# A gated DeltaNet trunk: the doubling solve's level zero and the state decay on GpSimd, beta times v on ScalarE, a new order of the four instruction streams

## The diff under test

A is produced with its sign turned (the product with the decays takes a factor -1), so the masks become +1 and Sbf and the norm weight take the sign. `u_zero` moves from two VectorE products to two GpSimd selections by index. The multiplication of the fp32 state by its decay leaves `state` on VectorE (four fused operations) for one GpSimd product `decay`, and `state` becomes one addition. ScalarE scales v by beta as it reads PSUM (`vscale`, four activations), and copies only k to `ktv`. In the head onehot and sel are built at t = 4, PE waits for the constants after the cumulative sums, and the weights of groups 1 are issued in iterations 1 and 3. All four streams have a new order. On ScalarE the functions that are not Copy or Square come per window in this order now: four runs of Silu, three of Exp, one of Ln (Silu, Exp, Silu, Exp, Silu, Ln, Silu, Exp); before they came as Exp, Silu, Exp with Ln, Silu, Exp, Silu.

```diff
-                e.wait_ge(S("bv"), x + 1)
+                freed(e, ("tr", n, c))
...
-                act(ktv[:].rearrange("p a b -> p (a b)"), gbank(("tr", n, c)).bitcast(BF16)[:, 0:768],
-                    AF.Copy).then_inc(gfree(("tr", n, c)), 1)
+                act(ktv[:].rearrange("p a b -> p (a b)"), gbank(("tr", n, c)).bitcast(BF16)[:, 0:256],
+                    AF.Copy).then_inc(S("ktv"), 1)
+
+            def vscale(n, c):
+                e.wait_ge(S("tr_mm"), 2 * n + c + 1)
+                if n >= 1:
+                    e.wait_ge(S("v_mm"), 2 * (n - 1) + c + 1)
+                pr = gbank(("tr", n, c)).bitcast(BF16)
+                for h in range(4):
+                    col = 4 * grp(n) + h
+                    i = act(bv[:, 4 * c + h, :], pr[:, (2 + h) * 128:(3 + h) * 128], AF.Copy,
+                            scale=beta[:, chk(n, c), col:col + 1])
+                i.then_inc(gfree(("tr", n, c)), 1)
...
-                    AF.Copy).then_inc(S("sbf"), 1)
+                    AF.Copy, scale=-1.0).then_inc(S("sbf"), 1)
...
-                i = tt(AQ[n % 2][:, 4 * c + 2 * kh:4 * c + 2 * kh + 2].rearrange("p a b c -> p a (b c)"),
-                       ex[x % 2][:].rearrange("p (a b) -> p a b", a=2),
-                       kkb.unsqueeze(1).to_broadcast([128, 2, 256]), ALU.mult)
+                i = stt(AQ[n % 2][:, 4 * c + 2 * kh:4 * c + 2 * kh + 2].rearrange("p a b c -> p a (b c)"),
+                        kkb.unsqueeze(1).to_broadcast([128, 2, 256]), -1.0,
+                        ex[x % 2][:].rearrange("p (a b) -> p a b", a=2), ALU.mult, ALU.mult)
                 i.then_inc(gfree(("kk", n, c)) if kh else S("aq"), 1)
-
-            def u_zero(n):
-
-                e.wait_ge(S("ueven"), n + 1)
-                freed(e, ("kk", n, 1))
-                Uo = U[n % 2][:, :, 1:128:2]
-                tt(Uo, AQ[n % 2][:, :, 0, 1:128:2], nm0[:].unsqueeze(1).to_broadcast([128, 8, 64]),
-                   ALU.mult).then_inc(S("u0a"), 1)
-                e.wait_ge(S("u0a"), n + 1)
-                tt(Uo, Uo, ident[:, 1:128:2].unsqueeze(1).to_broadcast([128, 8, 64]), ALU.add).then_inc(S("u0"), 1)
...
+                e.wait_ge(S("decayed"), rrc(x + 1))
+                fs = St[:].rearrange("p a b -> p (a b)")
+                tt(fs, fs, pbank(R1), ALU.add).then_inc(S("st"), 1)
...
-            stt(fl(nbeg), fl(beta), -1.0, f2(eg), ALU.mult, ALU.mult)
-            e.wait_ge(S("const_ready"), 1)
+            tt(fl(nbeg), fl(beta), f2(eg), ALU.mult).then_inc(S("gates"), 1)
+            e.wait_ge(S("gc"), 5)
...
+            def u_zero(n):
+                freed(e, ("kk", n, 1))
+                Uo = U[n % 2][:, :, 1:128:2]
+                if n > 1:
+                    e.wait_ge(S("v_mm"), 2 * (n - 1))
+                e.affine_select(out=Uo, in_=AQ[n % 2][:, :, 0, 1:128:2], pattern=[[0, 8], [-2, 64]],
+                                compare_op=ALU.is_equal, fill=0.0, base=0, channel_multiplier=1).then_inc(S("u0a"), 1)
+                e.wait_ge(S("u0a"), n + 1)
+                e.affine_select(out=Uo, in_=Uo, pattern=[[0, 8], [-2, 64]], compare_op=ALU.not_equal, fill=1.0,
+                                base=-1, channel_multiplier=1).then_inc(S("u0"), 1)
...
-            def vscale(n, c):
-                freed(e, ("tr", n, c))
-                if n >= 1:
-                    e.wait_ge(S("v_mm"), 2 * (n - 1) + c + 1)
-                for h in range(4):
-                    i = e.tensor_scalar(out=bv[:, 4 * c + h, :], in0=ktv[:, 2 + h, :],
-                                        scalar1=beta[:, chk(n, c), 4 * grp(n) + h:4 * grp(n) + h + 1], scalar2=0.0,
-                                        op0=ALU.mult, op1=ALU.add)
-                i.then_inc(S("bv"), 1)
...
+            def decay(n, c):
+                x = 2 * n + c
+                if n % 8 == 0 and c == 0:
+                    return
+                e.wait_ge(S("st"), x)
+                e.wait_ge(S("sbf"), x)
+                col = 4 * grp(n)
+                e.tensor_tensor(out=St[:], in0=St[:],
+                                in1=sdec[:, chk(n, c), col:col + 4].unsqueeze(2).to_broadcast([128, 4, 128]),
+                                op=ALU.mult).then_inc(S("decayed"), 1)
...
-                if s == 0 or s == 2:
+                if s == 1 or s == 2:
                     for i in range(8):
-                        weights(1 + s // 2, i)
-                if s == 0 or s == 5 or s == 10:
+                        weights(s, i)
+                g = {3: 1, 5: 2, 10: 3}.get(s)
+                if g:
                     for p in range(4):
-                        gate_weights(1 + s // 5, p)
+                        gate_weights(g, p)
...
+                if t == 4:
+                    for kh in range(2):
+                        put(onehot[kh][:], 0.0)
+                        for a in range(3):
+                            o2 = onehot[kh][:].rearrange("p (a b) -> p a b", a=2)
+                            pick(o2, o2, [[-1, 2], [0, 256]], NE, 1.0, -(32 * a + 2 * kh), 1)
+                    put(sel[:], 0.0)
+                    for a in range(3):
+                        pick(sel[:], sel[:], [[-1, 8], [0, 128]], NE, 1.0, -(32 * a + 4), 1)
+                if 5 <= t < 8:
+                    level_mask(t - 4)
                 if t >= 8:
...
-            for kh in range(2):
-                put(onehot[kh][:], 0.0)
-                for a in range(3):
-                    o2 = onehot[kh][:].rearrange("p (a b) -> p a b", a=2)
-                    pick(o2, o2, [[-1, 2], [0, 256]], NE, 1.0, -(32 * a + 2 * kh), 1)
-            put(sel[:], 0.0)
-            for a in range(3):
-                pick(sel[:], sel[:], [[-1, 8], [0, 128]], NE, 1.0, -(32 * a + 4), 1)
```

More of the change, by code:

```diff
@@ L106, in build_program @@
         Mb = gb_("Mb", [128, 8, 128], BF16)
-        ktv = gb_("ktv", [128, 6, 128], BF16)
+        ktv = gb_("ktv", [128, 2, 128], BF16)
         bv = gb_("bv", [128, 8, 128], BF16)
@@ L437, in pe_program @@
                     c_half(8 * w0, 1)
+                if 0 <= w2 < NW:
+                    q_lv(2 * w2 + 1, 6)
                 if 0 <= w1 < NW:
-                    m_lv(2 * w1, 2)
-                    ee(2 * w1 + 1, 1, 1)
+                    x0(2 * w1)
                 if 0 <= w2 < NW:
-                    ks(2 * w2 + 1, 1)
+                    z_half(2 * w2 + 1, 1, 0)
+                    z_half(2 * w2 + 1, 1, 1)
                 if 0 <= w1 < NW:
-                    q_lv(2 * w1, 2)
-                    x_lv(2 * w1, 2)
+                    m_lv(2 * w1, 1)
+                if 0 <= w2 < NW:
+                    vv(2 * w2 + 1, 0)
+                if 0 <= w1 < NW:
+                    ee(2 * w1 + 1, 0, 0)
+                    x_lv(2 * w1, 1)
+                    q_lv(2 * w1, 1)
+                if 0 <= w2 < NW:
+                    s_prod(2 * w2 + 1, 0)
                 if 1 <= w0 < NW:
@@ L449, in pe_program @@
                 if 0 <= w1 < NW:
+                    gg(2 * w1, 0)
+                    m_lv(2 * w1, 2)
+                if 0 <= w2 < NW:
+                    o_prod(2 * w2 + 1, 0)
+                if 0 <= w1 < NW:
+                    ee(2 * w1 + 1, 0, 1)
+                    x_lv(2 * w1, 2)
+                    q_lv(2 * w1, 2)
+                    z_half(2 * w1, 0, 0)
+                    z_half(2 * w1, 0, 1)
                     m_lv(2 * w1, 3)
                 if 0 <= w2 < NW:
+                    ks(2 * w2 + 1, 1)
+                if 0 <= w1 < NW:
+                    kk(2 * w1 + 1, 0)
+                if 0 <= w2 < NW:
                     ytr(2 * w2, 1)
+                if 0 <= w1 < NW:
+                    x_lv(2 * w1, 3)
+                    q_lv(2 * w1, 3)
+                if 0 <= w2 < NW:
+                    vv(2 * w2 + 1, 1)
+                if 0 <= w1 < NW:
+                    gg(2 * w1, 1)
+                    ktr(2 * w1, 0)
+                    ee(2 * w1 + 1, 1, 0)
+                    m_lv(2 * w1, 4)
                 if 1 <= w0 < NW:
@@ L456, in pe_program @@
                 if 0 <= w2 < NW:
-                    vv(2 * w2 + 1, 1)
+                    s_prod(2 * w2 + 1, 1)
                 if 0 <= w1 < NW:
-                    q_lv(2 * w1, 3)
-                    x_lv(2 * w1, 3)
+                    kk(2 * w1 + 1, 1)
+                    x_lv(2 * w1, 4)
+                    q_lv(2 * w1, 4)
+                if 0 <= w2 < NW:
+                    o_prod(2 * w2 + 1, 1)
+                if 0 <= w1 < NW:
+                    ee(2 * w1 + 1, 1, 1)
+                    m_lv(2 * w1, 5)
                 if 1 <= w0 < NW:
@@ L490, in pe_program @@
                     m_lv(2 * w1, 6)
+                    x0(2 * w1 + 1)
+                if 0 <= w2 < NW:
+                    ytr(2 * w2 + 1, 0)
                 if 1 <= w0 < NW:
@@ L509, in pe_program @@
                 if 1 <= w0 < NW:
+                    c_half(8 * w0 + 6, 0)
+                    c_half(8 * w0 + 6, 1)
+                if 0 <= w1 < NW:
+                    s_prod(2 * w1, 0)
```

(175 more changed lines are left out.)

235 lines of the change are left out of this document (50 added, 185 removed).

## The computation

```python
# per head, chunks of 64 tokens (the kernel takes two chunks as one 128 tile, its own block form)
q, k = l2_normalize(silu(conv4(x @ Wq))), l2_normalize(silu(conv4(x @ Wk)))
v, beta = silu(conv4(x @ Wv)), sigmoid(x @ Wb)
decay = tril(exp(g[:, None] - g[None, :]))
A = strict_tril((beta * k) @ k.T * decay)
u = solve(I + A, beta * v);  w = solve(I + A, beta * k * exp(g))
def step(s, ...):                       # 2048 tokens one after the other, 16 value heads
    v_new = u_c - w_c @ s
    o_c = q_dec @ s + (tril(q @ k.T) * decay) @ v_new
    s = s * state_decay + k_dec.T @ v_new
    return s, o_c
y = (rms_norm(o) * silu(z)) @ W_out     # then a second layer: W_in, conv3, gates, W_out
```

## The kernel as it stood

| | before |
|---|---|
| median of 3 runs | 1791.01 us (1790.48 to 1792.43) |
| the profiled execution: time, span of its slowest core | 1800.64 us, 1799.1 us |
| PE / DVE / ACT / POOL busy over the span | 87% / 62% / 53% / 53% |
| one window: the same piece of the chain of waits stands at 561.22 and at 619.09 us | 57.9 us |
| head: constants ready, first matmul of the pipeline's rows | 102.2 us, 120.1 us |
| share of the span that the scaling of v (POOL bv) stands on the chain | 1% |
| POOL square of q and k, 128x512 from fp32 / bf16 to bf16 / fp32 | 1.04 us each |
| granted TensorE clock, mean of the slowest core | 0.938 |

### One profiled run, no edit

How to read it: one execution, slowest core, us unless ns; L and a number is a source line. 1 busy time by engine, 2 the same in 40 slices (tenths; PEclk the granted TensorE clock), 3 DMA queues, 4 the chain that set the end, 5 groups by cost and what they waited for, 6 DMA issues and landing times.

```text
span 1799.1 us, 43474 instructions; the slowest of 8 cores (1777.1 to 1799.1 us)
## 1 busy us (share of the span) xinstructions
PE 1573.8 (87%) x13500; PEld 880.4 (49%) x13500; DVE 1116.9 (62%) x1901; ACT 949.0 (53%) x1968; POOL 953.8 (53%) x1839
## 2 busy tenths in 40 slices
PE   2528898889889988889888858999999999999997
PEld 1315555555555555556555543444444444444443
DVE  1617988888888988898788752555343434444211
ACT  3716787778777887778777852333111111111121
POOL 5656767676677667776676642223333333333233
PEclk9859999999999999999999977888999999999998
DMA  9240300010000010110001505445553223131142
GB/s 202 71 70 2 49 2 2 2 25 2 2 2 2 2 26 2 26 26 2 2 2 25 73 1 146 123 118 121 85 76 48 32 40 48 24 47 24 69 154 106
DMA packets 33534, 84.76 MB, mean 47 GB/s; under 512 B 3872, under 2 KB 4128, under 8 KB 33312
## 3 DMA queue, kind: packets, MB, share of 16 engines
q0 software_dynamic: 20496, 37.82, 14.6%
q1 hardware_dynamic: 12816, 44.15, 7.9%
HBM read 103.00 MB, written 16.78 MB: 67 GB/s over the span
## 4 chain that ended last, share of the span: by engine, by line
PE 60%; issue 12%; DVE 11%; POOL 10%; ACT 3%; DMA 2%; POOLq 1%; DVEq 1%; SPq 0%; ACTq 0%
PE psum L220 58%; DVE cacc L983 4%; PE psum L221 2%; DVE AQ L984 2%; POOL sq L1359 2%; POOL bv L1428 1%; ACT ex L660 1%; DVE Mb L984 1%; DVE St L983 1%; POOL rk L1386 1%; DMA AQ<-x 1%; DMA wn<-pre_norm_w 1%; DVE yb L983 1%; DVE U L983 1%; ACT cacc L660 1%
## 5 line engine op out<-in xcount | busy, mean ns | idle before, releaser
L983 DVE SCALAR_TENSOR_TENSOR cacc<-psum,gcw,cacc 128x512 f32<-128x512 f32 x384 | 284.0, 746 | 26.4 <-ACT cacc L660 14.4
L220 PE MATMUL psum<-yT,scwa 128*128 128x512 bf16 x1024 | 225.7, 383 | 1.5 <-ACT yT L950 1.5
L220 PE MATMUL psum<-yT,gw 128*128 128x512 bf16 x1024 | 222.3, 379 | 0.0
L220 PE MATMUL psum<-hT,yT 128*128 128x512 bf16 x768 | 199.5, 407 | 7.1 <-DVE scrA L983 4.3
L660 ACT ACTIVATE scrB<-psum 128x512 f32<-128x512 f32 x64 | 38.2, 597 | 289.8 <-PE psum L220 289.8
L984 DVE TENSOR_TENSOR Mb<-psum,mask 128x512 bf16<-128x512 f32 x192 | 131.9, 687 | 65.1 <-PE psum L220 64.1
L983 DVE SCALAR_TENSOR_TENSOR U<-psum,E_l,U 128x512 bf16<-128x512 f32 x192 | 143.0, 745 | 31.8 <-PE psum L220 31.2
L984 DVE TENSOR_TENSOR sc_cu<-psum,scrA 128x512 f32<-128x512 f32 x64 | 44.3, 692 | 190.4 <-PE psum L220 187.4
L220 PEld LDWEIGHTS psum<-yT,scwa 128*128 128x128 bf16 x1024 | 100.8, 99 | 124.4 <-issue 11.8
L220 PEld LDWEIGHTS psum<-yT,gw 128*128 128x128 bf16 x1024 | 100.2, 98 | 120.8
L660 ACT ACT_TABLE_LOAD x101 | 129.6, 1283 | 33.0 <-PE psum L220 24.5
(11 more groups left out here) (172 smaller groups left out, 3612.0 us busy)
## 6 DMA issues: line engine op xcount, KB each, us to landing
xs<-x SPq DMA_DIRECT2D x16, 512.0 KB, 5.2
scwa<-w_sc POOLq DMA_DIRECT2D x32, 256.0 KB, 7.0
mid<-xs SPq DMA_DIRECT2D x16, 512.0 KB, 6.0
xs<-mid SPq DMA_DIRECT2D x16, 512.0 KB, 3.9
gw<-w_sc POOLq DMA_DIRECT2D x32, 256.0 KB, 6.6
out<-xs SPq DMA_DIRECT2D x16, 512.0 KB, 2.6
AQ<-x SPq DMA_DIRECT2D x8, 512.0 KB, 6.3
yT<-x SPq DMA_DIRECT2D x8, 512.0 KB, 7.9
```

The source lines that it names most:

```text
L220: mm = lambda out, l, r, start=True, stop=True: e.matmul(out, lhsT=l, rhs=r, start=start, stop=stop)
L983: stt = lambda o, a, s, b, op0, op1: e.scalar_tensor_tensor(out=o, in0=a, scalar=s, in1=b, op0=op0, op1=op1)
```

## Expected

It took TensorE and VectorE to pace the pipeline together, with TensorE's 51.7 us a window as floor. From 1791 us it took 16 for the windows and 11 for the head, giving 1764 us, range 1737 to 1790.

## Measured

Run time went down by 3.7%.

| | before | after |
|---|---|---|
| median of all runs | 1791.01 us (5 runs) | 1724.65 us (5 runs) |
| median without the runs at a lower clock | 1791.01 us (5 runs) | 1723.82 us (3 runs) |
| ratio to before, 95% interval | | 0.9625 [0.9611, 0.9639] |
| profiled execution, span of its slowest core | 1799.1 us | 1722.8 us |
| PE / DVE / ACT / POOL busy over the span | 87 / 62 / 53 / 53% | 89 / 61 / 59 / 55% |

The change takes 66 us off the median of all runs and 67 us off the second median. In some executions the cores of one die show a lower granted clock and the time is longer (1901 and 1766 us of the five of after): the ratios, the second median and the times of the runs further down are of the other executions.

The account below looks back on a forecast made before the run.

Parts of the forecast that it names:

- the waits alternate between TensorE and VectorE: In the pipeline, TensorE (51.7 us a window) and VectorE (51.2) set the pace together in a window of 57.9 us.
- TensorE's 51.7 us are a floor near by, so 1.0 us a window, 16 us: In the pipeline, windows shrink only by what TensorE and VectorE idle for each other: 1.0 us each, 16 us.
- The head: Before the pipeline's first rows: some 11 and 6 us leave the chain, a few come back, 11 us gained.
- The loads of the engines: Per pipeline window: VectorE loses 5.7 us to about 45.5, ScalarE gains about 5.5 up to 52, GpSimd about even.
- The rival: In the pipeline, in-order ScalarE holds everything up: 1.3 us more a window, 1801 us; chance of slower 0.15.

Follow-up runs that it names:

- the kernel whose selections stood too late: Kernel before with the three moves in the old order, v scalings and level-zero selections placed later than in the moves-only run; 2019.2 us, ratio 1.1271.

## Afterwards

### Why the prediction was wrong

**The main cause of the measured outcome.** The kernel went from 1791.0 to 1723.8 us, and most of that is the moves and the order acting together. With the three moves (the level-zero selections and the state decay to GpSimd, the scaling of v to ScalarE) in the old order and the old head the kernel took 1790.0 us. With the new order and the new head but no moves it took 1766.0 us, of which about 17 us are the head. Both together, with the old head, took 1740.1 us. So of the 67 us about 17 are the head, about 8 the order alone (the interval leaves 9 on either side), 1 us or nothing the moves alone, and the other 41 or so exist only where both are made. The windows say the same: 58.35 us before, 58.15 with the moves alone, 58.31 with the order alone, 55.85 with both. No core of any of the first three is under 57.87 us, none of the last over 55.89.

**What binds, and why one step does not free it.** The prediction said that the waits alternate between TensorE and VectorE, and that the window can shrink only by what these two idle for each other. That reading missed GpSimd. TensorE's largest single wait before, between 180 and 940 us, was for squares of GpSimd, 26.5 us of the 82 us that it stood idle. TensorE and VectorE are released by each other, by GpSimd and by ScalarE, in a chain that runs round all four in-order streams once a window. Take one delay out and the next stands there. With the order alone the wait for squares was 0.9 us, and TensorE stood 30.6 us before U updates of VectorE (the steps that build the inverse factor); with the VectorE work put back alone into the changed kernel it was 30.5 us; in the changed kernel 4.0 us. With the scaling of v put back alone on GpSimd the squares' wait was 10.6 us, in the changed kernel 1.6 us, and the kernel took 1753.4 us. Each relief alone in the new order shortens a window by 0.6 us, both by 2.5 us.

**"TensorE's 51.7 us are a floor near by, so 1.0 us a window, 16 us": this step failed.** It took 2.5 us a window, 37.6 us in fifteen. The floor as such held, a window is 55.85 us; what was mis-sized is how far the window comes towards it, and the floor itself gave way a little. TensorE was busy 678.08 of 760 us before, 52.1 us a window, and 694.70 of 760 us after, 51.0 us; its idle time fell from 6.3 to 4.8 us a window. So 1.5 us is less waiting, which the prediction had sized at 1.0 without a row for the size. The other 1.0 us is matmul time, which it took as fixed: the mean busy time of a matmul in this stretch went from 678.08 / 8117 = 83.5 ns to 694.70 / 8546 = 81.3 ns, at a granted clock of 0.97 and 1.00 (full being 2.4 GHz, the lower level 1.2 GHz). In the row of the gate projection (wz with hT) the mean went from 414 to 379 ns in this stretch. The clock is no cause of its own: with the order alone the clock was 0.99 and a matmul took 81.6 ns, and the window stayed at 58.31 us, with 7.5 us idle.

**The drain was left out.** The sum held nothing for the end of the pipeline. From the last gate rows to the output projection it took 111.6 us and takes 98.9. With the moves alone it was 111.4 us, with the order alone 103.1, with the order and VectorE's relief 99.1. So the order brings 8.5 us of it and VectorE's relief in that order 4 more. A likely reason, not tested by itself, is that in the last iterations little other work stands beside the serial state, so that the position of its steps counts in full. The drain is 12.7 us, nearly half of all that was predicted.

**The head: mechanism right, size off.** Predicted were 17 us off the chain and a few given back, 11 in all. With the old head alone in the changed kernel the time was 16.3 us longer and the first rows came 17.2 us later, so next to nothing was given back. TensorE's cumulative sums start at 93.05 us instead of 102.47, and from there to the first rows it is 10.2 us instead of 17.6: the twelve loads, 6.6 us on GpSimd, are no longer issued there. That onehot and sel are now built at t = 4 cost nothing: GpSimd was idle 20 us of the first 45.

**The loads of the engines were nearly right, but they did not decide.** VectorE was to lose 5.7 us a window, down to 45.5: it lost (1116.9 - 1051.3) / 16 = 4.1 us and came to 636.32 / 760 x 55.85 = 46.8. The four state operations had been counted at 341 ns each, but they overlap, and the timeline of before has all four in 1.11 us; that is 1.0 of the 1.6 us. ScalarE was to rise to 52 us: 697.38 / 760 x 55.85 = 51.2, with scalings of v at 394 ns (283 had been assumed from the squares), a k copy at 400 ns, and eight table loads at 1.283 us. The rival, that ScalarE becomes what everything waits for, did not come true, but part of it is there: TensorE waits 20.3 us for ScalarE between 180 and 940 us, 7.2 us before. The selections cost 764 ns each (768 and 760), not the 0.62 us taken from contiguous tiles in the head.

The Trainium skill (ScalarE: Activation LUTs, section "What ACT_TABLE_LOAD costs") gives 1283 ns for a load and another 1380 ns for a drain at each switch. The trace agrees on the load. It shows no drain in this kernel's chain: the copy ahead of the load ends at 577.24 us, the load starts at 577.26 us and takes 1.28 us, and the next exponential starts at 578.56 us. The measurement decides: a switch cost 1.3 us here.

```profile
577.26 1.28 ACT L661
578.56 0.61 ACT grow L661
```

### What to carry to other kernels

In a software pipeline of in-order streams, a move of work and the order around it are one change. Neither is to be judged from a trial of it alone: here the moves alone were worth 1 us at most, the order alone about 8 us, and the pair 51 us. When a wait is to be removed, look for the next one of the same period in the view of waits, and count the engine's busy time as movable where its granted clock is below full. Price the fill and the drain of the pipeline apart from its windows: nearly a fifth of this gain lay in the drain.

### What was not expected of the hardware

A selection by index on a 128x512 bf16 tile with stride two took GpSimd 760 to 768 ns, the same as VectorE's two operations on that tile (743 and 765 ns), while on a contiguous 96x512 tile it took 617 ns. The two tiles differ in partitions too, so it is not shown that the stride is the reason. ScalarE's 128x128 copy with a scale took 394 ns from a bf16 PSUM tile, its square of a 128x128 fp32 tile 302 ns. And the granted clock between 180 and 940 us was 0.97 before, with 6.3 us idle a window, and 1.00 after, with 4.8; it was 0.89 in the kernel whose selections stood too late, where TensorE was busy 570.52 of 760 us and single waits reached 8.9 us. The sum of the idle time does not decide it: with the order alone the clock was 0.99 at 7.5 us idle a window.
